# Loading x whole ahead of the weights, squares summed on TensorE, and a new order of work in attention

## The diff under test

**Start.** x comes in four transfers of four chunks with 3392 B in a row, all ahead of unit 0, into `x_all`, which lies in the last two weight slots (11 and 12); ACT copies the window part to `x_win` once all chunks are used, and `load(11)` waits for that (`x_moved`) and for `h_whole_ready`. The squares of all 212 tokens are summed over chunks and partitions by 16 fp32 matmuls with a block of ones; DVE picks each token's sum from the diagonal (L674) and computes the inverse norm in 11 steps, now ahead of the first `split_lo`. Unit 0 is whole. The activation chunks are split in the order 1, 2, 0. POOL's sums are gone.

**Attention.** Queries and probabilities are turned with PE transposes by the plain identity. The order of the keys is reversed in the DRAM row instead, and read backwards in L726 and in POOL's mask step. The probabilities themselves are multiplied by the inverse denominators (L742, 848 columns). Both copies of the turned probabilities are made by ACT. There are three bias slots, and POOL masks the next biases only after `probs_ready`, the second multiplication of the block. The second half of the result is split (`copy_o_hi`, `write_o_lo`) in the next block, and the unit splits of a block are one unit further ahead and stand behind the softmax steps.

```diff
+    X_SLOTS = [LO_SLOTS - 2, LO_SLOTS - 1]
+    H_FIRST = [1, 2, 0]
...
+                if u == X_SLOTS[0]:
+                    sp.wait_ge(x_moved, 1)
+                    sp.wait_ge(h_whole_ready, 1)
...
-                sp.dma_start(x_old[:, chunks, :], x_in[:, chunks, 0:OLD]).then_inc(x_landed[n], 16)
-                sp.dma_start(x_win[:, chunks, :], x_in[:, chunks, OLD:KEYS]).then_inc(x_landed[n], 16)
-                load(n)
-            for u in range(DG, UNITS):
+                sp.dma_start(x_all[:, chunks, :].rearrange("p k t -> p (k t)"), x_in[:, chunks, :].rearrange("p k t -> p (k t)")).then_inc(x_landed[n], 16)
+            for u in range(UNITS):
                 load(u)
...
+                    if old is not None:
+                        for half in range(2):
+                            load_bias(2 * old + half + BIAS_SLOTS)
+                        pool.wait_ge(probs_ready, 2 * old + 2)
                     for half in range(2):
-                        mask_bias(new, half)
+                        mask_bias(2 * new + half)
...
+            square_x(0)
+            square_x(1)
+            first_h_hi(1)
+            square_x(2)
+            square_x(3)
+            first_h_hi(2)
+            split_hi(1)
+            split_hi(2)
+            first_h_hi(0)
+            nc.scalar.copy(x_win[:], x_all[:, :, OLD:KEYS]).then_inc(x_moved, 1)
...
-                    nc.vector.tensor_tensor(mirror_scaled[0:WIN, half], mirror[0:WIN, :].unsqueeze(1).broadcast_to([WIN, 4, WIN]),
-                                            row_rinv[0:WIN, half, :].unsqueeze(2).broadcast_to([WIN, 4, WIN]), ALU.mult).then_inc(mirror_ready, 1)
+                    nc.vector.tensor_tensor(probs[0:WIN, half], probs[0:WIN, half], row_rinv[0:WIN, half, :].unsqueeze(2).broadcast_to([WIN, 4, KEYS]),
+                                            ALU.mult).then_inc(probs_ready, 1)
...
+            for n in range(DG):
+                pe.wait_ge(squared, n + 1)
+                for c in range(4 * n, 4 * n + 4):
+                    last = nc.tensor.matmul(ps[:, 6, 0:KEYS], ones_block[:], sq_start[:, c, :], start=(c == 0), stop=(c == KC - 1))
+            last.then_inc(ssq_done, 1)
...
+            multiply_whole(U_KV, 0, scaled_x[:, FIRST_SLOT[0], :, OLD:KEYS], WIN, True, False)
+            multiply_whole(U_KV, 1, scaled_x[:, FIRST_SLOT[0], :, 0:OLD], OLD, True, False).then_inc(units_done, 1)
...
                     if new:
-                        pe.wait_ge(o_lo, 2 * old + half + 1)
+                        pe.wait_ge(pt_ready, 2 * old + half + 1)
+                        if half == 0:
+                            pe.wait_ge(o_lo, 2 * old + 1)
...
-                        nc.tensor.matmul(ps[:, pt_bank(old, half), j * WIN:(j + 1) * WIN], probs[0:WIN, half, j, 0:OLD], mirror_scaled[0:WIN, half, j, :],
-                                         start=True, stop=True)
+                        nc.tensor.transpose(ps[:, pt_bank(old, half), j * WIN:(j + 1) * WIN], probs[0:WIN, half, j, 0:OLD], ident[0:WIN, 0:WIN])
```

272 lines of the change are left out of this document (134 added, 138 removed).

## The program it belongs to

```python
for i in range(2):
    h = rmsnorm(x, norm_mix[i])
    x = x + (attention(h) if i == 0 else pool_mixer(h))
    h = rmsnorm(x, norm_ffn[i])
    x = x + conv_gated_mlp(h)

# attention: 32 query heads, 4 key heads of 64, window of 128 keys
q, k = rmsnorm(q) * q_gain, rmsnorm(k) * k_gain      # per head
s = q @ k.T / 8 + rel_bias[:, bucket(i - j)]          # masked to the band
m = max(max(s), sink); p = exp(s - m)
p = p / (sum(p) + exp(sink - m))
o = (p @ v) @ w_o
# conv_gated_mlp: u = h @ w_up (2048 x 11264); causal conv of width 3;
#                 (silu(gate) * val) @ w_down (5632 x 2048)
```

## Baseline

| | |
|---|---|
| median of 3 runs | 953.69 us (943.04, 953.69, 953.97) |
| the profiled execution, its own time | 942.34 us |
| its span on the slowest core (6) | 940.4 us (all cores 931.3 to 940.4) |
| busy | PE 886.8, DVE 698.1, ACT 587.6, POOL 117.2 us |
| DMA | 301.37 MB, 320 GB/s over the span |
| granted PE clock, mean of the cores | 0.976 to 0.985 |

### Its profile

The page is one execution under the profiler, slowest core; times in us unless marked ns, Lnnn a source line. Parts: engine busy times, 40 slices in busy tenths (PEclk is TensorE's granted clock), DMA queues, the critical chain, the costliest instruction groups (busy, mean ns, idle before and its releaser), DMA issues.

```text
span 940.4 us, 9825 instructions; the slowest of 8 cores (931.3 to 940.4 us)
## 1 busy us (share of the span) xinstructions
PE 886.8 (94%) x3690; PEld 525.7 (56%) x3690; DVE 698.1 (74%) x835; ACT 587.6 (62%) x659; POOL 117.2 (12%) x165
## 2 busy tenths in 40 slices
PE   2898898999999999999999999799999999999997
PEld 1555556655555566566566566455555555555455
DVE  4846768986778778778778788458777787776877
ACT  3445555767666666666666587347666676656665
POOL 3556331061000000000000001540000000000000
PEclk9999988999999999999999999889999999999999
DMA  8999964899999999999999999999999999999993
GB/s 237 331 320 328 312 208 153 262 340 343 344 335 337 344 344 342 326 339 343 342 330 342 344 343 330 344 343 337 338 342 344 329 345 344 345 333 342 342 347 127
DMA packets 46510, 301.37 MB, mean 320 GB/s; under 512 B 7293, under 2 KB 9655, under 8 KB 10368
## 3 DMA queue, kind: packets, MB, share of 16 engines
q1 hardware_dynamic: 45264, 297.76, 93.6%
q0 software_dynamic: 1200, 3.00, 1.4%
HBM read 300.43 MB, written 0.30 MB: 320 GB/s over the span
## 4 chain that ended last, share of the span: by engine, by line
PE 76%; DMA 8%; DVE 7%; POOL 4%; ACT 2%; issue 2%; SPq 1%; ACTq 0%; POOLq 0%
PE ps L883 17%; PE ps L884 17%; PE ps L885 17%; PE ps L873 16%; DMA raw<-in_w_units 3%; DMA raw<-in_w_last 3%; DVE w_lo L610 3%; ACT w_hi L427 1%; PE ps L893 1%; DMA x_win<-in_x 1%; PE ps L894 1%; PE ps L1055 1%; DVE probs L706 1%; POOL head_mean L289 1%; POOL sq_start L359 1%
## 5 line engine op out<-in xcount | busy, mean ns | idle before, releaser
L610 DVE TENSOR_TENSOR w_lo<-raw,w_hi 128x2048 fp32r<-128x2048 f32 x232 | 535.7, 2321 | 90.8 <-ACT w_hi L427 87.8
L427 ACT CAST w_hi<-raw 128x2048 fp32r<-128x2048 f32 x232 | 439.2, 1903 | 81.0 <-DMA raw<-in_w_units 32.6
L883 PE MATMUL ps<-w_hi,h_win 128*84 128x512 f32 (+2 forms) x600 | 251.0, 418 | 15.5 <-DVE w_lo L610 15.5
L884 PE MATMUL ps<-w_lo,h_win 128*84 128x512 f32 (+2 forms) x600 | 237.8, 396 | 0.0
L885 PE MATMUL ps<-w_hi,h_win 128*84 128x512 f32 (+2 forms) x600 | 237.2, 395 | 0.0
L873 PE MATMUL ps<-raw,h_whole 128*84 128x512 f32 (+2 forms) x400 | 183.3, 602 | 0.0
L883 PEld LDWEIGHTS ps<-w_hi,h_win 128*84 128x84 f32 (+2 forms) x600 | 87.7, 146 | 73.5 <-issue 20.4
L884 PEld LDWEIGHTS ps<-w_lo,h_win 128*84 128x84 f32 (+2 forms) x600 | 87.6, 146 | 52.4 <-issue 8.8
L885 PEld LDWEIGHTS ps<-w_hi,h_win 128*84 128x84 f32 (+2 forms) x600 | 87.5, 146 | 52.3 <-issue 1.1
L873 PEld LDWEIGHTS ps<-raw,h_whole 128*84 128x84 f32 (+2 forms) x400 | 59.3, 149 | 95.9 <-issue 88.3
L883 PE MATMUL ps<-w_hi,g_hl 128*82 128x512 f32 x176 | 72.8, 414 | 0.4 <-DVE w_lo L610 0.4
(11 more groups left out here) (146 smaller groups left out, 659.6 us busy)
## 6 DMA issues: line engine op xcount, KB each, us to landing
raw<-in_w_units SPq DMA_DIRECT2D x260, 1024.0 KB, 14.9
raw<-in_w_last SPq DMA_DIRECT2D x22, 1024.0 KB, 29.0
bias_a<-bias_rows_dram POOLq DMA_DIRECT2D x4, 278.2 KB, 9.6
bias_b<-bias_rows_dram POOLq DMA_DIRECT2D x4, 278.2 KB, 10.4
x_old<-in_x SPq DMA_DIRECT2D x4, 256.0 KB, 8.7
x_win<-in_x SPq DMA_DIRECT2D x4, 168.0 KB, 10.4
taps<-in_taps POOLq DMA_DIRECT2D x1, 352.0 KB, 4.7
out<-x_half SPq DMA_DIRECT2D x2, 128.0 KB, 1.7
```

The source lines that it names most:

```text
L427: nc.scalar.copy(w_hi[:, s % HI_SLOTS], raw[u % LO_SLOTS][:]).then_inc(hi_split, 1)
L610: nc.vector.tensor_tensor(w_lo[u % LO_SLOTS][:], raw[u % LO_SLOTS][:], w_hi[:, s % HI_SLOTS].bitcast(F32), ALU.subtract).then_inc(lo_split, 1)
L883: nc.tensor.matmul(o, hi, w_hi[:, hi_at, k, :], start=(first and k == 0), stop=False)
L884: nc.tensor.matmul(o, hi, w_lo[lo_at][:, k, :], start=False, stop=False)
```

## Expected

Transfers bound the kernel, with holes where PE's attention is slow. Terms -8.8 - 0.3 - 0.2 - 13.6 + 2 = -21 us, plus 1 for the clock, gave 920 profiled and 925 us forecast, range 910 to 941.

## Measured

The edit saved 3.1% of the run time.

The changed kernel took 921.18 us in the median of 4 runs (919.78, 920.28, 922.08, 932.83), the kernel before 951.15 us in the median of 4 beside it. The ratio is 0.969, with a 95% interval of 0.9625 to 0.9757: about 30 us faster. The forecast was 925 us with a range of 910 to 941. (In some runs, as in that of 932.83 us, the cores of one die or both have a lower granted clock and take longer; the ratios leave such runs out, and experiments 7 and 9 to 12 are read only on cores and stretches without it.) The profiled execution took 919.78 us with a span of 917.6 us on core 7, against 942.34 us before: 22.6 us less, where the sum said 22.

The account below looks back on a forecast made before the run.

Parts of the forecast that it names:

- What bounds it: Transfers bound it, with holes worth at most 31 us; PE gains up to about 172 us move the end in full.
- The start: Up to unit 3: done at 41.3 us where before it was 50.1, a gain of 8.8 us, from 7 to 10.
- The second block: Attention: first turn 13.3 us into the block, 11.5 us of PE left; 24.8 us against 25.0, so no gain.
- The third and fourth blocks: Attention: 19.5 and 20 us, together 13.6 less; bounds 18.1 less and 5.1 less.
- D + 10.6: Softmax blocks: PE's first turn 10.6 us after D, the end of the last unit, instead of 8.6.
- The last block: Attention: inherits DVE's backlog and waits for `o_lo` ahead of the scores; 2 us more, bounds 0 and 4.
- The clock: Attention blocks: some time at the lower clock level goes with PE's waits; 1 us of gain added.
- The masks and products: Attention: eight products each meeting a 1.97 us mask would lose 8 us, end near 928; `probs_ready` keeps masks behind them.
- (a): Rival: only the start counts, blocks stay at 24 to 26 us, gain 9 to 12, 931 to 944 us; chance 0.17.
- (d): Rival: the start gives nothing and the blocks give half, 935 to 948 us; chance 0.06.
- (b): Rival: transfer holes filled, blocks reach 17.5 us and the clock stays up, 911 to 922 us; chance 0.12.
- (c): Rival: slower, DVE's cycle in the blocks reaches 27.4 us by three costs together, some 957 to 962 us; chance 0.05.

Follow-up runs that it names:

- experiments 7 and 9 to 12: Changed kernel with, in turn: extra PE work in first MLP (926.5 us); masks ahead of attention; x in two transfers per part; a split put back; nothing altered.
- runs 1 and 2: Kernel before with only the new start, ratio to before 0.991; then with only the new attention, ratio 0.981.
- run 6: Changed kernel with the keys turned 15 times in place of once in the attention; ratio to before 0.980, end 2.6 us later than the changed kernel.
- run 9: Changed kernel with two biases masked before the keys' norm and the third right behind it; units 7 to 27 took 90.4 and 90.3 us against 93.0.
- run 4: Changed kernel with the turns as fp32 matmuls by the identity in place of transposes; ratio to before 0.981, units 7 to 27 took 97.7 us.
- run 3: Changed kernel without the hold that keeps POOL's masks behind DVE's second product; ratio to before 0.982, units 7 to 27 took 97.3 us.
- run 11: Changed kernel with a split between the two denominators and the first denominator ahead of the queries' scaling; units 7 to 27 took 90.1 and 89.6 us.

## Afterwards

### Why the prediction was right, and where it was not

**What bounds it: right.** The rates, the holes and the rule, by which time gained ahead of 172 us moves the transfers and the end one for one, hold in the sums of runs 1 and 2. On the slowest cores PE gained 24.7 us up to unit 27 (147.5 against 172.2), unit 39 landed 22.6 us earlier and the span is 22.8 shorter. But the rule was put too widely: it holds for gains and losses as seen at the end of the attention. A delay of PE inside it cost 3.5 us of 10.2 (run 6).

**The start: right in sum, with misses that cancel.** The gain is 8.3 us on the slowest cores and 7.5 in the median (8.8 predicted). The first landings were 3 us later than predicted (unit 0 at 15.0 and not 11.5): the queue moved 192 to 255 GB/s from 2 to 10 us, not 340. That cost nothing, because PE was held by the squares until 16.8. The squares ended at 16.9 in place of 15.9. They took 7.9 us, as forecast (7.7); it was the table ahead of them that landed 0.9 us later (8.49 and not 7.57). The picks and the inverse norm took 2.9 us (16.97 to 19.87) where 3.7 were charged, so the first split was there at 22.2 (22.1) all the same. Unit 0 ended at 23.8 (22.9), unit 3 at 41.8 (41.3).

**The first block: right.** 12.8 in place of 13.4 us; with the query group, 0.6 gained, of 0 to 0.6.

**The second block: the cause half right, the size in part luck.** The cause was named (splits and masks of the first block keep DVE), but the chain goes on through POOL: the norm of the next queries stands behind the masks. Run 9 shows the price. The size was 24.8 (from 25.0), and on the slowest core it is 23.9; in the median of the cores it is 22.6 in one profile and 23.8 in the other, from 26.0. The turn came 12.0 us into the block (13.3 predicted). Behind it the prediction charged 11.5 us, where its own figures for the third block leave 17.5 - 8.6 = 8.9; the trace has 12.0, of which 3.1 were lost to the lower clock level (half of the 6.3 us in which PE was busy at 0.50; run 9, without that loss, has 9.1). The 2.6 us that were counted too many stood in for a loss that was not foreseen.

**The third and fourth blocks: shorter than predicted.** 19.5 and 20 us were predicted; 17.9 and 18.0 were measured on core 7, 18.0 and 18.5 in the median. On the slowest cores that is 17.2 us less in place of 13.6. In the median of the cores the sum of the two fell from 50.2 to 36.4 us, 13.8 less: the forecast of the gain fits there only because the row it started from was a slow core's (53.1). The term that was mis-sized is "the last split runs some 2 to 3 us into the next block, which puts the first turn there at D + 10.6". In the third block the split ran to D + 1.6 and the scores to D + 2.7, so the backlog was over before it mattered, and the turn stood at D + 8.8. In the fourth the split ran to D + 2.5, PE waited 1.21 us, and the turn stood at D + 9.7. The backlog was there, but cost 0 and 1.2 us in place of 2 each. The product's cost was taken as 1.0 us and is 1.04; L726 took no more for its reversed read; the turns cost 1.0 us of PE each (8.0 for eight), the upper end of what was given, so they aren't what made the blocks shorter than predicted.

**Where the attention's 15 us come from.** Two parts were taken out one at a time: the transposes are worth 4 to 5 us (run 4), the hold on the masks about 4 (run 3; the kernel before had no such hold and a shorter product, so this is what the hold saves now and not a part of the difference by itself). The reason given for most of the gain, the softmax of both halves without a split between, is right for the third and fourth blocks and not for the sum: run 11 puts a split back (and moves a denominator) and is 3 us faster up to unit 39. What was overlooked is the clock: 8.5 - 3.4 = 5.1 us of the 15.7 in the median of the cores are time at the lower level that went with PE's waits. Neither run 3 nor run 4 brings more than 2 us of that back, so it would belong in the main to the rest: the order of the lists, the copies moved to ACT and the results written in the next block, which no run takes apart.

**The last block: right.** 2.5 us more on the slowest cores (2 predicted). In the median of the cores it is 20.2, so 1.3 more.

**The clock: sized wrong and counted twice.** The prediction adds 1 us for it. Its block times are built from prices at the full level and set against measured blocks of 26.2 and 26.9 us, which held 3.4 us each of loss at the lower level, so the 13.6 contains that gain already. Measured up to unit 27, the loss fell by 5.1 us on the slowest cores (from 1.7 in the start and 8.5 in the attention to 5.1), and in the median from 2.6 and 8.5 to 3.4. The second block stayed at 0.86, behind PE's wait of 4.68 us.

**The masks and products: kept apart, as the order said.** With the hold no product is stretched. Without it one of the eight is, and two smaller steps (run 3). The prediction's 8 us as the worst case isn't eight times 1.97, which would be 15.8, and it gives no reason for the half. Its sentence from the Trainium skill, page "SBUF — State Buffer", section "Who interferes with whom", that whoever issues first (the prediction writes "starts") holds the pair, can't be read off the starts of the records: in run 3 the steps of DVE recorded 0.6 to 0.7 us ahead of a mask were the ones that waited, and in the second block above the mask recorded 0.6 us ahead of a split was; but on the same core the split recorded at 79.51, 0.2 us ahead of a mask at 79.68, took its usual 2.28 us while the mask took 3.98. When each of them took the pair can't be seen in the records.

**The tail** was 12.0 us in place of 11.0, within what cores of one kernel differ by (10.8 to 12.6).

**The rivals.** (a) and (d) fall with runs 1 and 2. (b), the holes filled, was nearer than its chance said: its conditions, blocks near 17.5 us and a clock that stays up, were met in the third and fourth blocks, and 275 GB/s in one slice is all that is left of the big hole. (c) needed three costs at their worst, and only one was seen, in part: masks that catch splits (POOL's mean for a mask is 3.8 us in place of 2).

The median came out 4 us under the forecast. The profiled gain was 22.6 us, the ratio of the medians says 30: the interval reaches from 23 to 36 us, so the profile pair lies just below it, and the repeated measurement (0.9745, 24 us) agrees with the sum. That sum is 22 partly because misses cancel: on the slowest cores 3.6 us more in the third and fourth blocks, and about 1 more in the second, than the rows were forecast to give, against 1 us less in the start and the last block, the 1 us for the clock, and 2 us of PE's gain that did not reach the end.

### What to carry to other kernels

When transfers run at their limit in the long stages, look for the stretches in which loads land without a queue: there compute time reaches the end in full, and elsewhere only what outlasts the queue does, which the time from issue to landing tells. Put a number on each stretch with an added delay before tuning one; ours showed in one run that the second block didn't wait for TensorE, and the next one (run 9) that it waited for two GpSimd steps. A GpSimd step that shares SBUF with VectorE did best here where VectorE idled, early, and not merely behind the step that it would disturb. Price a wait of TensorE with the clock behind it: 4.68 us of waiting cost 3.1 us more. And read a change of order over all blocks and more than one core, since what one block gains the last one may pay.

### What was not expected of the hardware

A VectorE product was stretched from 1.04 to 3.62 us, and steps of 84x4 elements from 0.15 to 2.65 us, by GpSimd steps of 2.0 us that are recorded as starting 0.6 to 0.7 us later. The first of two GpSimd masks took 9.19 us in place of 2 beside three splits, which took no longer than alone. Loads behind four transfers of x with 3392 B rows landed 3 us later than the bytes at 340 GB/s say. And 1.74 MB in rows of 512 and 336 B delayed the units behind them by no more than 1 to 3 us against rows of 3392 B.
